# Latent attention over the prompt: values taken once a head instead of once a query tile

### What does this kernel compute?

```python
def mla_attention(q_nope, q_pe, k_nope, k_pe, v, q_pos, k_pos):
    scale = (NOPE_B + ROPE_B) ** -0.5          # 64 + 32
    k_chunk = k_pos // CHUNK                    # 64
    def block(qs, pos):                         # 128 queries
        qn, qp = qs
        s = (jnp.einsum("bqhn,bkhn->bhqk", qn, k_nope)
             + jnp.einsum("bqhe,bke->bhqk", qp, k_pe)).astype(jnp.float32) * scale
        mask = k_chunk[None, :] <= (pos // CHUNK)[:, None]
        p = jax.nn.softmax(jnp.where(mask, s, -jnp.inf), axis=-1)
        return jnp.einsum("bhqk,bkhe->bqhe", p, v).astype(v.dtype)
    return over_query_blocks(block, (q_nope, q_pe), q_pos)
```

### What does the change do?

The values of a head are taken once, after its four query tiles have all been transposed: the meta product has 512 query columns at once, and key tile k has the columns of all query tiles from k on (512, 384, 256 or 128). `mla_eT` holds a whole head's transposed probabilities, twice; the meta part has its own tile `mla_eM`. The output of a head is one PSUM bank of 64 partitions by 512, evicted by one copy. Queries and values are read from `qbT`, `vb_tok` and `vb_meta` directly, and the GpSimd staging of `mla_qs` and `mla_vs` and its semaphores are gone. The loops go over all H * QT steps instead of pairs of heads.

```diff
-        mla_eT, = run(names["ukT"][0], ("mla_eT", [P, 2, QT + 1, P]))
-        mla_vs, = run(names["mla_eT"][1], ("mla_vs", [P, 2, QT + 1, VB]))
-        mla_qs, = run(names["uk"][0], ("mla_qs", [P, 2, SEQ]))
+        mla_eT, = run(names["o_lat"][0], ("mla_eT", [P, 2, QT, SEQ]))
+        mla_eM, = run(names["uk"][0], ("mla_eM", [META, 2, SEQ]))
...
-        def mla_out(u):
-            return (ps[:, 3, 0:P], ps[:, 2, 256:256 + P])[u % 2]
+        def mla_out(h):
+            return ps[VB * (h % 2):VB * (h % 2 + 1), 3, 0:SEQ]
...
 TensorE
-                def values(i2, u):
-                    hh, i = divmod(u, QT)
-                    step = l * H * QT + i2 * 2 * QT + u
-                    if i == 0:
-                        e.wait_ge(a["vs"], l * H + i2 * 2 + hh + 1)
-                    e.wait_ge(a["pT"], step + 1)
-                    e.wait_ge(a["out_done"], step - 1 if u else step)
-                    if u % QT == 1:
-                        e.wait_ge(a["max"], step + 3)
-                    e.sem_inc(past_wait, 1)
-                    out = mla_out(u)[VB * hh:VB * (hh + 1)]
-                    mm(out, mla_vs[0:META, hh, 0, :], mla_eT[0:META, u % 2, 0, :], start=True, stop=False)
-                    for k in range(i + 1):
-                        last = mm(out, mla_vs[:, hh, 1 + k, :], mla_eT[:, u % 2, 1 + k, :], start=False, stop=(k == i))
+                def values(h):
+                    e.wait_ge(a["pT"], l * H * QT + (h + 1) * QT)
+                    e.wait_ge(a["out_done"], l * H + max(h - 1, 0))
+                    e.sem_inc(past_wait, 1)
+                    v = slice(h * VB, (h + 1) * VB)
+                    mm(mla_out(h), vb_meta[0:META, v], mla_eM[:, h % 2, :], start=True, stop=False)
+                    for k in reversed(range(QT)):
+                        last = mm(mla_out(h)[:, P * k:SEQ], vb_tok[:, k, v], mla_eT[:, h % 2, k, P * k:SEQ], start=False, stop=(k == 0))
                     last.then_inc(a["out"], 1)
...
-                def two_heads(i2, final):
-                    for u in range(2 * QT):
-                        then = step_after(i2, u, 2, final)
-                        if then and u:
-                            scores(*then)
-                        late_part(i2, u)
-                        if u:
-                            values(i2, u - 1)
-                        turn(i2, u)
-                    if not final:
-                        scores(*step_after(i2, 2 * QT - 1, 3, final))
-                    values(i2, 2 * QT - 1)
-                for u in range(3):
-                    scores(0, u, first=u < 2)
-                for i2 in range(H // 2):
-                    two_heads(i2, i2 == H // 2 - 1)
+                e.wait_ge(qb_done, l * H + H)
+                e.sem_inc(past_wait, 1)
+                for g in range(3):
+                    scores(g, first=g < 2)
+                for g in range(H * QT):
+                    if 0 < g < H * QT - 2:
+                        scores(g + 2)
+                    late_part(g)
+                    if g and g % QT == 0:
+                        values(g // QT - 1)
+                    turn(g)
+                values(H - 1)
...
 ScalarE
-                    act(mla_eT[0:META, u % 2, 0, :], tpt[0][0:META, 0, :], ACT.Copy)
-                    act(mla_eT[:, u % 2, 1:2 + i, :], tpt[0][:, 1:2 + i, :], ACT.Copy).then_inc(a["pT"], 1)
+                    act(mla_eM[:, h % 2, cols], tpt[0][0:META, 0, :], ACT.Copy)
+                    act(mla_eT[:, h % 2, 0:i + 1, cols], tpt[0][:, 1:2 + i, :], ACT.Copy).then_inc(a["pT"], 1)
...
 VectorE
-                    copy(one(obT[rows, ds(i2, 1), i * P:(i + 1) * P]), mla_out(u)[rows]).then_inc(a["out_done"], 1)
+                    copy(obT[VB * (h % 2):VB * (h % 2 + 1), h // 2, :], mla_out(h)).then_inc(a["out_done"], 1)
...
+                for g in range(H * QT):
+                    i2, u = divmod(g, 2 * QT)
+                    if g + 1 < H * QT:
+                        finish(g + 1)
+                    if g + 2 < H * QT:
+                        maxima(g + 2)
+                    if g > QT and g % QT == 1:
+                        outputs(g // QT - 1)
+                    if u == 2:
+                        split(l, B_LATE + i2 + 1)
+                    e.drain()
+                outputs(H - 1)
...
 GpSimd
-                        copy(dst[rows, hh], one(src[rows, ds(i2 * 2 + hh, 1), META:NEW])).then_inc(a["qs"], 1)
-                            copy(mla_vs[0:META, hh, 0, :], vb_meta[:, ds(h * VB, VB)])
-                            copy(mla_vs[:, hh, 1:, :], vb_tok[:, :, ds(h * VB, VB)])
```

More of the change, by code:

```diff
@@ L178, in build @@
         ckv_tok, = run(ZX, ("ckv_tok", [P, len(TILES), KV_LORA + ROPE]))
-        mla_eT, = run(names["ukT"][0], ("mla_eT", [P, 2, QT + 1, P]))
-        mla_vs, = run(names["mla_eT"][1], ("mla_vs", [P, 2, QT + 1, VB]))
-        assert names["mla_vs"][1] <= names["ukT"][1]
-        mla_qs, = run(names["uk"][0], ("mla_qs", [P, 2, SEQ]))
+        mla_eT, = run(names["o_lat"][0], ("mla_eT", [P, 2, QT, SEQ]))
+        assert names["mla_eT"][1] <= names["ukT"][1]
+        mla_eM, = run(names["uk"][0], ("mla_eM", [META, 2, SEQ]))
         c_past, kr_past, c_mn = run(ZX, ("c_past", [P, 4, KV_LORA]), ("kr_past", [P, 4, ROPE]), ("c_mn", [P, KV_LORA]))
@@ L290, in build @@
             att[kind] = {n: sem(f"{kind}_{n}") for n in
-                         ("qs", "scores", "max", "exp", "p", "turned", "pT", "out", "out_done")}
-        att["mla"]["vs"] = sem("mla_vs")
+                         ("scores", "max", "exp", "p", "turned", "pT", "out", "out_done")}
+        att["diff"]["qs"] = sem("diff_qs")
         qa_mm, qa_done = sem("qa_mm"), sem("qa_done")
@@ L355, in late_units, with mla_scores @@
             return ((0, 0), (0, 1), (1, 2), (2, 3), (3, 5), (5, 6), (6, 7), (7, 8))[u]
-        def mla_scores(u):
-            return ps[:, 0:3, :].rearrange("p b n -> p (b n)")[:, 512 * (u % 2):512 * (u % 2) + PM]
-        def mla_out(u):
-            return (ps[:, 3, 0:P], ps[:, 2, 256:256 + P])[u % 2]
+        def mla_scores(g):
+            return ps[:, 0:3, :].rearrange("p b n -> p (b n)")[:, 512 * (g % 2):512 * (g % 2) + PM]
+        def mla_out(h):
+            return ps[VB * (h % 2):VB * (h % 2 + 1), 3, 0:SEQ]
         def gate_place(t):
@@ L683, in mla_prompt, with scores, turn @@
                 a = att["mla"]
-                def scores(i2, u, first=False):
-                    hh, i = divmod(u, QT)
+                rows = slice(0, NOPE + ROPE)
+                def scores(g, first=False):
+                    h, i = divmod(g, QT)
                     n = META + P * (i + 1)
-                    step = l * H * QT + i2 * 2 * QT + u
-                    if i == 0:
[L690 to L693, removed]
+                    e.wait_ge(a["max"], l * H * QT if first else l * H * QT + g - 1)
                     e.sem_inc(past_wait, 1)
-                    rows = slice(0, NOPE + ROPE)
-                    for c, (lo, hi) in enumerate(((0, min(n, 512)), (512, n))):
+                    q = qbT[rows, h, META + P * i:META + P * (i + 1)]
+                    for lo, hi in ((0, min(n, 512)), (512, n)):
                         if lo < hi:
-                            last = mm(mla_scores(u)[:, lo:hi], mla_qs[rows, hh, P * i:P * (i + 1)],
-                                      one(kbT[rows, ds(i2 * 2 + hh, 1), lo:hi]), start=True, stop=True)
+                            last = mm(mla_scores(g)[:, lo:hi], q, kbT[rows, h, lo:hi], start=True, stop=True)
                     last.then_inc(a["scores"], 1)
[L702 to L706, removed]
+                def turn(g):
+                    i = g % QT
+                    e.wait_ge(a["p"], l * H * QT + g + 1)
+                    e.wait_ge(a["pT"], l * H * QT + g)
                     e.sem_inc(past_wait, 1)
-                    p = ms[:, u % 2]
+                    p = ms[:, g % 2]
                     mm(tpt[0][0:META, 0, :], p[:, 0:META], ident, is_transpose=True, start=True, stop=True)
@@ L712, in turn, with late_part @@
                     last.then_inc(a["turned"], 1)
-                def values(i2, u):
-                    hh, i = divmod(u, QT)
-                    step = l * H * QT + i2 * 2 * QT + u
-                    if i == 0:
-                        e.wait_ge(a["vs"], l * H + i2 * 2 + hh + 1)
-                    e.wait_ge(a["pT"], step + 1)
-                    e.wait_ge(a["out_done"], step - 1 if u else step)
-                    if u % QT == 1:
-                        e.wait_ge(a["max"], step + 3)
+                def values(h):
+                    e.wait_ge(a["pT"], l * H * QT + (h + 1) * QT)
+                    e.wait_ge(a["out_done"], l * H + max(h - 1, 0))
                     e.sem_inc(past_wait, 1)
-                    out = mla_out(u)[VB * hh:VB * (hh + 1)]
-                    mm(out, mla_vs[0:META, hh, 0, :], mla_eT[0:META, u % 2, 0, :], start=True, stop=False)
-                    for k in range(i + 1):
```

(111 more changed lines are left out.)

### What did one profiled run look like?

The page is one execution under the profiler, slowest core; times in us unless marked ns, Lnnn a source line. Parts: engine busy times, 40 slices in busy tenths (PEclk is TensorE's granted clock), DMA queues, the critical chain, the costliest instruction groups (busy, mean ns, idle before and its releaser), DMA issues.

```text
span 2954.0 us, 53031 instructions
## 1 busy us (share of the span) xinstructions
PE 2737.9 (93%) x17564; PEld 2528.0 (86%) x17564; DVE 1453.4 (49%) x2602; ACT 936.7 (32%) x2032; POOL 259.6 (9%) x684
## 2 busy tenths in 40 slices
PE   6899989989999999999988999898998999999997
PEld 5876779867789899999988668797777989999997
DVE  5644322244455673755647342213445556647375
ACT  3334322345531331222233332233455123223132
POOL 3100100110000110101001001002000001001010
PEclk8989989999999999999989899899999999999998
DMA  3221113431122222222223102145111322222222
GB/s 122 54 67 32 43 47 89 139 108 50 40 72 76 62 78 65 77 66 75 61 66 66 39 25 64 38 125 172 39 48 40 91 69 65 70 75 75 66 71 77
DMA packets 379120, 206.95 MB, mean 70 GB/s; under 512 B 66694, under 2 KB 368892, under 8 KB 378962
## 3 DMA queue, kind: packets, MB, share of 16 engines
q1 hardware_dynamic: 351842, 185.88, 22.5%
q10 hardware_dynamic: 22528, 10.75, 1.2%
q0 software_dynamic: 4592, 8.35, 0.9%
HBM read 186.53 MB, written 20.56 MB: 70 GB/s over the span
## 4 chain that ended last, share of the span: by engine, by line
PE 84%; DVE 5%; issue 4%; ACT 4%; DVEq 2%; DMA 1%; ACTq 0%; SPq 0%; POOLq 0%; POOL 0%
PE ps L610 22%; PE ps L614 21%; PE ps L611 21%; PE ps L727 2%; PE ps L812 1%; PE ps L783 1%; PE ps L698 1%; PE ps L665 1%; PE ps L725 1%; PE ps L668 1%; PE ps L810 1%; DVE w_lo L1735 1%; PE tp L711 1%; ACT d_s L1362 1%; PE ps L919 1%
## 5 line engine op out<-in xcount | busy, mean ns | idle before, releaser
L610 PE MATMUL ps<-hn_hi,w_hi 128*128 128x328 f32 x2848 | 912.1, 327 | 26.4 <-issue 11.1
L611 PE MATMUL ps<-hn_lo,w_hi 128*128 128x328 f32 x2848 | 885.4, 316 | 0.0
L614 PE MATMUL ps<-hn_hi,w_lo 128*128 128x328 f32 x2848 | 667.9, 316 | 0.0
L1735 DVE TENSOR_TENSOR w_lo<-w_raw,w_hi 128x1024 fp32r<-128x1024 f32 x300 | 367.1, 1224 | 516.5 <-ACT w_hi L1277 512.1
L1277 ACT ACTIVATE w_hi<-w_raw 128x1024 fp32r<-128x1024 f32 x300 | 316.6, 1057 | 863.6 <-PE ps L614 644.5
L610 PEld LDWEIGHTS ps<-hn_hi,w_hi 128*128 128x128 f32 x2848 | 545.1, 191 | 52.1 <-issue 46.3
L611 PEld LDWEIGHTS ps<-hn_lo,w_hi 128*128 128x128 f32 x2848 | 546.2, 192 | 1.9
L614 PEld LDWEIGHTS ps<-hn_hi,w_lo 128*128 128x128 f32 x2848 | 491.1, 191 | 0.0
L610 PE MATMUL ps<-s_hi,w_hi 128*128 128x328 f32 x704 | 221.9, 321 | 18.6 <-DVE w_lo L1735 14.1
L611 PE MATMUL ps<-s_lo,w_hi 128*128 128x328 f32 x704 | 221.4, 320 | 0.0
L614 PE MATMUL ps<-s_hi,w_lo 128*128 128x328 f32 x704 | 167.8, 321 | 0.0
(11 more groups left out here) (347 smaller groups left out, 4097.7 us busy)
## 6 DMA issues: line engine op xcount, KB each, us to landing
w_raw<-in_w_in SPq DMA_DIRECT2D x98, 512.0 KB
w_raw<-in_w_up SPq DMA_DIRECT2D x88, 512.0 KB
w_raw<-in_w_down SPq DMA_DIRECT2D x32, 512.0 KB
out<-tok_out ACTq DMA_DIRECT2D x32, 256.0 KB, 2.3
k_past<-in_cache_a_k SPq DMA_DIRECT2D x16, 512.0 KB, 5.2
v_past<-in_cache_a_v SPq DMA_DIRECT2D x16, 512.0 KB, 3.8
w_raw<-in_w_a_br SPq DMA_DIRECT2D x16, 512.0 KB
w_raw<-in_w_out SPq DMA_DIRECT2D x16, 512.0 KB
```

What stands on the lines that cost most here:

```text
L610: mm(dst[:, c, :], w_hi[:, slot, k, :], x_hi[:, k, cols], start=(k == 0), stop=False)
L611: mm(dst[:, c, :], w_hi[:, slot, k, :], x_lo[:, k, cols], start=False, stop=False)
L614: last = mm(dst[:, c, :], w_lo[:, slot, k, :], x_hi[:, k, cols], start=False, stop=(k == nk - 1))
L1735: tt(w_lo[:, slot], w_raw[:, slot], w_hi[:, slot].bitcast(F32), ALU.subtract).then_inc(w_split[slot], 1)
```

### How long did it take before?

| | |
|---|---|
| time, median of 3 runs | 2953.32 us (2951.71 to 2954.91) |
| profiled execution, its time | 2955.57 us |
| profiled execution, span | 2954.0 us |
| TensorE (PE) busy | 2737.9 us, 93% |
| VectorE (DVE) busy | 1453.4 us, 49% |
| ScalarE (ACT) busy | 936.7 us, 32% |
| GpSimd (POOL) busy | 259.6 us, 9% |

### What was predicted before the run?

TensorE was taken to set the end of the latent-attention stages; 0.87 us per head over sixteen heads in two layers made 13.9 us, less about 2 us taken back, giving 2941 us, between 2932 and 2949.

### Faster or slower?

The kernel now needs 1.2% less time.

The kernel after takes 2917.38 us (median of 4 runs, 2916.84 to 2924.14) against 2953.37 us before: a ratio of 0.9883, 95% interval 0.9866 to 0.9901, so 29 to 40 us faster. The profiled execution took 2916.91 us, its span is 2915.3 us.

What follows compares the result with a forecast made beforehand.

Steps and rivals of the forecast that it cites:

- merging: Latent-attention value products: one entry per head in place of four removes 3 x 0.29 = 0.87 us, 13.9 us in all.
- what the forecast held to be off TensorE's path: Latent-attention stage: the GpSimd staging copies and three of four output evictions were held to be off the path.
- The columns: Value products: the change keeps their columns, 14 products of 128 in a head becoming 512 + 1,280; 0.109 us per 128-column instruction.
- The 2 us taken back: Stage ends: last head's whole values with a longer eviction, first head's waits without value work to cover them; about 2 us.
- The GpSimd staging is off the path: Latent-attention stage: the GpSimd copies of queries and values were held off the path, so removing them was given no gain.
- The other side: 48 transposes lose value work ahead, exposing copies and maxima: 0.4 us each, 19.2 us, near 2,959 us; slower 0.07.

### Why was the prediction right in direction and too small?

12 us were forecast and 36 measured. The mechanism forecast is there at about the size forecast, but it is only a third of the gain. The rows at a granted clock of 1.00 give 11 us to merging the value products, 9 us to waits that fell away when the output tiles got a PSUM bank of their own, and 2 us to a shorter wait for the gate projection: 22 us together. The other 14 us go with a higher granted clock, and why it was higher is open.

- **The step that failed: what the forecast held to be off TensorE's path.** It priced the value products alone, held three of four output copies to be off the path and gave the waits that go with them no term. But the old output tile lay in a bank that the scores also use, so in each head but a layer's first the widest scores waited for an output copy, and one value step waited for a maximum. With the outputs in a bank of their own and everything else as before, a head took 11.67 us in place of 12.31: 0.64 us, 9 us in fourteen heads. That kernel was only 4.9 us faster (0.3 to 10), since TensorE then waited 2.31 us in place of 1.85 for the gate.
- **The step that held: merging.** The forecast said that a query tile's values lose 0.29 us on the change from one kind of product to the next, so that one block a head in place of four saves 0.87 us. TensorE does set the end of the latent-attention stages, and each change between the value products of the 16 meta rows and those of the 128-row key tiles cost it 0.14 us. Putting the old order of the products back inside the new block of a head, with nothing else changed, made the block 4.17 us in place of 3.29 and the kernel 2941.0 us in place of 2921.8; the block explains 14 of these 19 us. With the values taken by query tile again and the rest as after, the kernel took 2937.6 us, and a head lost 0.81 us.
- **The columns.** The forecast counted time by columns, not by instructions. Right: with the products of the key tiles cut into ten of 128 columns again in the new block, the kernel took 2917.0 us.
- **The 2 us taken back** for the whole value block at the stage's end. Right: in the last head of a stage the block saves nothing and costs 0.17 us, which makes 11 us of merging where sixteen heads at 0.81 would be 13. The first head, for which a cost was taken off as well, reached its widest scores 4.7 us into the stage in both kernels.
- **The GpSimd staging is off the path.** Right as far as the time shows: taken out alone, the kernel went from 2952.57 to 2952.59 us. In the timeline it had a price: a VectorE normalising on the way to the gate took 0.51 us beside a GpSimd copy and 0.36 us without, 0.15 us at six waits.
- **A second missing term: the gate wait.** It fell from 1.85 to 1.55 us, 1.8 us at six waits. The staging is part of it, as said; the rest, by the timeline, is that VectorE's output copy no longer stands ahead of the normalising.
- **The other side.** It was feared that 48 transposes would wait 0.4 us each, 19.2 us. They did lose cover, but less: the wait for normalised probabilities came at one step of most heads, 0.16 to 0.37 us, and was 0.91 us at the stage's last. In the first layer it makes 3.0 us where it was 0.9 before. The head times above contain it.
- **What the clock added.** No term of the forecast stood for it. Over the whole span the granted clock has a median of 0.948 in 31 executions before and 0.952 in eight after; at equal clock the two kernels differ by 20 to 25 us, which fits the 22 us of the rows. In the latent-attention stages the clock fell to 0.50 to 0.72 behind all six waits for the gate before, and after behind two of six in one execution and four of six in another. It isn't settled what decides it: with the output tiles moved, and a longer wait of 2.31 us, two of six stayed at 1.00; with the values by query tile in the new loops, and 1.55 us, one of six. The time outside the stages moved between 2696 and 2710 us over eight profiled executions without an order by kernel, and the one of the kernel before was the longest.

The Trainium skill, page "TensorEngine Tiling (Array Packing)", section Key Properties, says that changing the tiling mode, unlike changing the tile, drains TensorE. The 0.14 us between 16 and 128 rows fits that, though no trace names the mode that a product runs in. Changes of the columns alone show no such loss: from a transpose of 16 columns to one of 128 the next instruction starts after 0.11 us, as in an even stream.

### What carries over to other kernels?

Where TensorE sets the end, count the changes between products with few rows (16 here) and products with 128, not the instructions: gather the few-row products into one and put the others behind it. When a diff gives a tile its own PSUM bank, price the waits that go with the sharing as a term of their own, and look for the next wait (here ScalarE's gate), which takes part of that gain back. Before reading a difference of some 10 us in 2,900, set the granted clocks of the executions side by side.

### What did the runs show of the hardware?

A change between 16-row and 128-row float32 products costs 0.14 us in both directions at a granted clock of 1.00; before the experiments only the sum of 0.29 us a step was known, and not that it lies between those two kinds. Twenty instructions of the key tiles' value products, of 128 columns each, took 2.33 us to the next instruction and eight of 128 to 512 columns 2.30 us, so loading weights for each narrow product cost next to nothing, 0.03 us for twelve more instructions. One unchanged program ran between 2915.74 us at a mean granted clock of 0.955 and 2932.46 us at 0.949. A VectorE normalising of 128x272 elements took 0.51 us while GpSimd copied 128x256, and 0.36 us alone. Behind an idle time of 1.55 us before a gate product, in one and the same execution, TensorE ran the next 6 us at a granted clock of 1.00 in four cases and of 0.72, a mean between its levels of 1.2 and 2.4 GHz, in two. In the first layer of that execution the last value block ran at 0.50, the lower level, and its products of the key tiles took 4.53 us in place of 2.37.
